# z from raw fp32 weights, signs kept through the triangular solve, later query taps, six more weight buffers and half-by-half last products in an eight-core encoder block

## The edit

Six edits:

1. **z from raw weights.** Blocks 24 to 27 (NATIVE) get no hi and lo. PE multiplies the raw fp32 block by h_own, a new fp32 copy of the own tokens' h (DVE adds hi and lo once, stage "own"): 8 fp32 matmuls in place of 24 f32r ones. The four raw buffers come free when PE has multiplied, not when lo is made; SP waits for that (multiplied).
2. **Signs.** The diagonal blocks are copied as they are; Y holds minus the inverse (diagonal -1, solve subtracts), and the sign is taken back in the copies behind it (TTc to aT_all, T64); Ns is copied without the factor. The copy of the last head's diagonal blocks goes from POOL to ACT, as does the first "spread", one step earlier. SOLVES_AT is 3 a step in place of 4 and 2; the taps of value features 2 and 3 run 4 steps earlier in the table; ACT empties value jobs 3 and 4 after the first Ns copies.
3. **conv_q.** DVE only empties PSUM in the step; norm, taps and so the silu come a step later (finish_query), behind R.
4. **Six more raw buffers** (MORE_AT): memory that attention, values and y leave free; blocks 56, 57, 58, 61, 62 and 68 go there first, then all 17 are used in turn. The three gains become three buffers, two of them loaded later from ACT's queue.
5. **Last products by half.** proj(0) goes ahead of the downs; down(9) and down(10) are done for the left half, then for the right; the first residual comes after the left half.
6. **Last norm.** The second column half of ple is done in two quarters of 256 columns; hi of the last two blocks, 134 and 135, is made after the first 1/rms; the last squares, products and gains go by quarter.

The diff, cut to its core:

```diff
-SOLVES_AT = {15: 1, 16: 4, 17: 4, 18: 4, 19: 4, 20: 4, 21: 2, 22: 2, 23: 2, 24: 2, 25: 1}
+SOLVES_AT = {15: 1, 16: 3, 17: 3, 18: 3, 19: 3, 20: 3, 21: 3, 22: 3, 23: 3, 24: 3, 25: 2}
-SILUS_AT = (24, 24, 38, 40)
+SILUS_AT = (24, 24, 39, 40)
...
+RAW = EARLY_RAW + WIDE_RAW
+MORE_AT = tuple(FIRST_LATE + n for n in (4,5,6,9,10,16))
...
+NATIVE = {n for n, _, _ in JOBS[Z_JOB].pieces}
...
+                elif last in NATIVE:
+                    sp.wait_ge(multiplied, BLOCK_MARK[last])
...
-                    if name == "diag":
+                    if name == "diag" and n < B_HEADS - 1:
...
-                            g.tensor_scalar(Lc[quarter(q), n::B_HEADS, :], aT_all[quarter(q), n::B_HEADS, quarter(q)],
-                                            -1.0, None, ALU.mult)
+                            g.tensor_copy(Lc[quarter(q), n::B_HEADS, :], aT_all[quarter(q), n::B_HEADS, quarter(q)])
...
                     if name == "diag" and n == B_HEADS - 1:
 
+                        act.wait_ge(aT_made, B_HEADS)
+                        for q in range(4):
+                            last = A(Lc[quarter(q), n::B_HEADS, :], aT_all[quarter(q), n::B_HEADS, quarter(q)], ACT.Copy)
+                        last.then_inc(diag_made, 1)
...
+            def finish_query(j):
+
+                f = JOBS[j].feature
+                dve.drain()
+                TTs(cq[:, :], cq[:, :], rstd[:, S - Q_COLS:S], ALU.mult)
+                taps_of_query(qb[:, f - FEATS, :], cq[:, :], f).then_inc(conv_made, 1)
...
+                if n in NATIVE:
+                    pe.wait_ge(own_made, 1)
+                    pe.wait_ge(raw_loaded[raw_slot(n)], 16 * (RAW_BEFORE[n][1] + 1))
+                    last = mm(bank_of(j), h_own[:, k, :], raw[raw_slot(n)][:, half_of(part)], start=first, stop=end)
...
-            ahead.to(last_block(("ple", 0), HALF))
-            for c in range(2):
-                job_done(dve, ("down", GROUPS - 1, c))
-                residual(c, pair_b[:, half_of(c)], 1)
+            ahead.to(last_block(("down", GROUPS - 1, 1)))
+            job_done(dve, ("down", GROUPS - 1, 0))
+            dve.wait_ge(gain_loaded[1], 16)
+            residual(0, pair_b[:, half_of(0)], 1)
+            ahead.to(last_block(("proj", 1)))
+            job_done(dve, ("down", GROUPS - 1, 1))
+            residual(1, pair_b[:, half_of(1)], 1)
...
+            for c in range(2):
+                for v in (GROUPS - 2, GROUPS - 1):
+                    pe.wait_ge(hidT_lo, v + 1)
+                    stream(("down", v, c), hidT[v % 2], pair_b[:, half_of(c)], begins=False, ends=v == GROUPS - 1)
```

More of the change, by code:

```diff
@@ L216, in mark_before @@
     return JOB_MARK[LAST_OLD] if n == FIRST_IN_OLD else BLOCK_MARK[W_BEFORE[n]]
+NATIVE = {n for n, _, _ in JOBS[Z_JOB].pieces}
+MADE = [sum(1 for m in range(n + 1) if m not in NATIVE) for n in range(N_BLOCKS)]
 def makeable(b):
@@ L338, in stages @@
     for r in range(ROUNDS):
-        put(r0 - 1 + 2 * r, "spread", r)
+        put(r0 - (1 if r else 2) + 2 * r, "spread", r)
         for n, name in enumerate(("n32", "u32", "n64", "u64")):
@@ L349, in stages @@
     last = c0 + 3 * (TILES - 1)
+    put(last - 3, "own")
     put(last - 1, "kq")
@@ L357, in stages @@
     put(ATTENTION0 - 1, "score")
-    return [sorted(at.get(n, []), key=lambda stage: stage[0] == "taps") for n in range(ATTENTION0)]
+    return [sorted(at.get(n, []), key=lambda stage: (stage[0] == "taps") - (stage[0] == "spread")) for n in range(ATTENTION0)]
 STAGES = stages()
@@ L487, in hybrid_block @@
         junk = at("junk", [P, D], f32, 104 * K)
-        gains = at("gains", [P, 3, D], f32, 128 * K)
+        gains = [at(f"gain{n}", [P, D], f32, o * K) for n, o in enumerate((144, 0, 4))]
         xg = at("xg", [P, D], f32, 140 * K)
@@ L634, in to @@
                 while self.next <= min(last, N_BLOCKS - 1):
-                    self.make(self.next)
+                    if self.next not in NATIVE:
+                        self.make(self.next)
                     self.next += 1
@@ L1025, in _ @@
             round_half(mT[0], 1, pair_b[:, half_of(1)], mT_ready, 2, mT_hi)
+            job_done(act, ("branch_a", 1))
+            for n in range(1, 3):
+                act.dma_start(gains[n][:, :], gains_d[:, n, :]).then_inc(gain_loaded[n], 16)
             def squares(n, c):
@@ L1308, in _ @@
                         biased(0)
+                for j in ENDED[step - 1] if step else ():
+                    if JOBS[j].kind == "conv_q":
+                        finish_query(j)
                 ahead.to(weights_by(step - 1))
@@ L1443, in piece @@
                 first, end = i == 0, i == len(job.pieces) - 1
-                if first or job.pieces[i - 1][0] != n:
+                if (first or job.pieces[i - 1][0] != n) and n not in NATIVE:
                     lo_wait(pe, n)
```

213 lines of the change are left out of this document (142 added, 71 removed).

## The program it belongs to

```python
h = rmsnorm(x, g_mix)
proj = h @ w_in        # q,k,v of A | q,k,v of B before the conv | z | beta | decay | gates a, b
y_a = chunked_band_attention(q_a, k_a, v_a, rel_bias)          # 8 heads of 64, own chunk + 8 before it
c = silu(causal_depthwise_conv(conv_in, conv_w))               # 4 taps over q, k, v of B
o_b = gated_delta_rule(q_b, k_b, v_b, g, beta)                 # 4 heads of 128, scan over the sequence
y_b = rmsnorm(o_b, w_onorm) * silu(z)
merged = sigmoid(gate_a) * (y_a @ w_branch_a) + sigmoid(gate_b) * (y_b @ w_branch_b)
x = x + merged @ w_out
gu = rmsnorm(x, g_ffn) @ w_gate_up
x = x + (silu(gu[:, :2816]) * gu[:, 2816:]) @ w_down
x = x + sigmoid(rmsnorm(x, g_ple) @ w_ple_gate) * (p @ w_ple_proj)
return rmsnorm(x, g_final)
```

## Baseline

| what | value |
|---|---|
| device time, three runs | 483.16, 484.5 (median), 507.0 us |
| profiled execution | 487.53 us |
| span of its slowest core (core 4) | 485.5 us; 2.0 us lie around it |
| spans of the eight cores | 465.5 to 485.5 us |
| mean granted TensorE clock of cores 0 to 7 | 0.973, 0.966, 0.969, 0.982, 0.923, 0.924, 0.963, 0.966 |
| busy share on core 4 | PE 92%, weight load 80%, DVE 72%, ACT 60%, POOL 9% |
| read from HBM | 82.84 MB, 172 GB/s over the span |

### Its profile

How to read it: one execution, slowest core, us unless ns; L and a number is a source line. 1 busy time by engine, 2 the same in 40 slices (tenths; PEclk the granted TensorE clock), 3 DMA queues, 4 the chain that set the end, 5 groups by cost and what they waited for, 6 DMA issues and landing times.

```text
span 485.5 us, 7311 instructions; the slowest of 8 cores (465.5 to 485.5 us)
## 1 busy us (share of the span) xinstructions
PE 446.2 (92%) x2760; PEld 389.4 (80%) x2760; DVE 350.5 (72%) x505; ACT 290.2 (60%) x481; POOL 46.1 (9%) x54
## 2 busy tenths in 40 slices
PE   1999999779999999999999989998889899999893
PEld 1989999779998889999989856787667688888572
DVE  3975746676888964426564978867798899888883
ACT  4924773674204275543424958759478778777685
POOL 0000126553000444000000000000000000000000
PEclk9999999978888888888889989999999999999987
DMA  7812065211112312142622499928799899999931
GB/s 192 317 53 78 9 125 86 45 43 45 34 34 78 114 48 92 42 174 86 207 79 86 129 302 348 354 92 253 264 322 301 299 318 351 346 308 334 342 134 43
DMA packets 22979, 83.86 MB, mean 173 GB/s; under 512 B 2560, under 2 KB 2848, under 8 KB 22816
## 3 DMA queue, kind: packets, MB, share of 16 engines
q1 hardware_dynamic: 21312, 76.43, 46.8%
q10 hardware_dynamic: 1056, 4.87, 3.4%
q0 software_dynamic: 576, 2.10, 2.9%
HBM read 82.84 MB, written 0.54 MB: 172 GB/s over the span
## 4 chain that ended last, share of the span: by engine, by line
PE 56%; DVE 14%; DMA 13%; ACT 7%; issue 5%; POOL 2%; DVEq 2%; ACTq 0%; POOLq 0%; SPq 0%
PE acc L1664 11%; DMA raw<-blocks 9%; PE acc L1468 9%; PE acc L1454 5%; PE pair_a L1468 5%; PE one L1505 4%; DVE w L625 4%; PE pair_b L1664 3%; PE one L1454 3%; PE acc L1462 2%; PE pair_a L1521 2%; PE one L1704 2%; DMA gcb<-gc_rows 2%; DMA x_sb<-x_t 2%; DVE kvb L1133 1%
## 5 line engine op out<-in xcount | busy, mean ns | idle before, releaser
L621 ACT ACTIVATE w<-raw 128x1024 fp32r<-128x1024 f32 x62 | 63.8, 1055 | 38.2 <-DMA raw<-blocks 22.0
L625 DVE TENSOR_TENSOR w<-raw,w 128x1024 fp32r<-128x1024 f32 x62 | 76.2, 1254 | 11.2 <-ACT w L621 10.9
L625 DVE TENSOR_TENSOR wl<-raw,wl 128x1024 fp32r<-128x1024 f32 x54 | 63.9, 1220 | 3.9 <-ACT wl L621 3.8
L1468 PE MATMUL acc<-h_new,w 128*128 128x320 f32 x328 | 57.7, 330 | 0.0
L621 ACT ACTIVATE wl<-raw 128x1024 fp32r<-128x1024 f32 x54 | 54.2, 1055 | 5.1 <-DMA raw<-blocks 4.5
L1468 PEld LDWEIGHTS acc<-h_new,w 128*128 128x128 f32 x328 | 52.7, 207 | 0.1
L1664 PE MATMUL acc<-wl,hT 128*128 128x512 f32 x204 | 50.2, 397 | 0.1
L1664 PEld LDWEIGHTS acc<-wl,hT 128*128 128x128 f32 x204 | 38.4, 191 | 9.4 <-DVE wl L625 0.5
L1133 DVE SCALAR_TENSOR_TENSOR kvb<-convin,params,kvb 128x1024 f32<-128x1024 f32 x24 | 33.0, 1374 | 8.0 <-ACT kvb L853 6.4
L1468 PE MATMUL pair_a<-h_new,w 128*128 128x320 f32 x184 | 31.2, 325 | 0.0
L1468 PEld LDWEIGHTS pair_a<-h_new,w 128*128 128x128 f32 x184 | 29.4, 205 | 0.0
(11 more groups left out here) (281 smaller groups left out, 883.5 us busy)
## 6 DMA issues: line engine op xcount, KB each, us to landing
raw<-blocks SPq DMA_DIRECT2D x136, 512.0 KB, 8.8
x_sb<-x_t SPq DMA_DIRECT2D x8, 512.0 KB, 11.7
bias<-bias ACTq DMA_DIRECT2D x4, 640.0 KB, 7.5
gcb<-gc_rows POOLq DMA_DIRECT2D x4, 512.0 KB, 9.0
gains<-gains ACTq DMA_DIRECT2D x1, 1536.0 KB, 13.2
x_res<-x_own ACTq DMA_DIRECT2D x1, 512.0 KB, 5.4
out<-out_sb SPq DMA_DIRECT2D x2, 256.0 KB, 2.2
consts<-consts SPq DMA_DIRECT2D x1, 324.0 KB, 15.8
```

The source lines that it names most:

```text
L621: nc.scalar.activation(w_part(n, 0), raw_block(n), ACT.Copy).then_inc(hi_made, 1)
L625: nc.vector.tensor_tensor(w_part(n, 1), raw_block(n), w_part(n, 0).bitcast(f32), ALU.subtract).then_inc(lo_made, 1)
L1468: last = mm(bank_of(j)[:, :job.width], w_part(n, a)[:, part * P:(part + 1) * P], h, start=(first and a + b == 0), stop=(end and a == 1))
```

## Expected

PE's waits on core 6, and the low clock behind them, were taken as the bound. Terms -3.7 - 1.3 - 2.7 - 0.5 - 2.2 = -10.4 made 483.7 into 473.3, with 2.0 around it 475.3, median 474.5 us; range 467 to 482.

## Timing with the edit

Change in run time: -1.5%.

The changed kernel takes 477.56 us (median of four runs, 476.1 to 477.85) where the kernel before, on the same chip, takes 485.37 (median of four, one of 507.0). The ratio is 0.985, with a 95% interval of 0.980 to 0.990: 7.4 us faster (5.1 to 9.6), within 2%. Ratios are of the fast runs alone, here without the one of 507.0 us. Measured once more in five rounds it is 0.985 again, [0.981, 0.989]. The forecast was 474.5; the median lies halfway between it and rival 1 (480.5).

What follows compares the result with a forecast made beforehand.

Steps and rivals of the forecast that it cites:

- rival 1: Waits only move: ACT still late for Ns, gate's wait still loses the clock; -4.0, 480.5 us; chance 0.21.
- Gate and clock: First to last score: shorter wait for gate_sb keeps PE's clock up; -2.7 us, bounds 0 and -6.4.
- z's +1.5: z as eight fp32 products costs PE 1.5 us more (+0.9 to +3.5), covered by its wait for gate_sb.
- Signs and inverse: Inverse in the scan: earlier solve, shorter PE waits for Ns, less low clock; -3.7 us, bounds 0 and -7.2.
- conv_q and z: Scan: R ahead of norm and taps, -1.3 us; z in fp32, +1.5 us, taken as hidden in the gate's wait.
- Buffers and end: Six more buffers in the FFN, -0.5 us; reordered last products and last norm, -2.2 us.
- rival 3: A denser PE gets clock 0.81: FFN +15 us (489.5), or 300 to 448 us +35 (509); chance 0.06.
- Rival 4: z's buffers delay SP's issue, block 39 lands 3 us later, gate's wait not shortened; 479.8 us, chance 0.06.
- 6.2 without the gate: Gain forecast without the gate's term: 7.7 us, or 6.2 if z's 1.5 has no wait to hide in.

Runs made afterwards that it cites:

- experiment 1: Changed kernel with z back in three f32r passes: ratio to the kernel before 0.986; changed kernel with the last two bias loads three steps later: 0.972.
- experiment 4: Changed kernel with conv_q as before, norm, taps and silu of the query back in their own step: ratio to the kernel before 0.988.
- experiment 3: Changed kernel, one edit each: diagonal copies on POOL, 0.983; value taps one step ahead of their silu, 0.986; last two value silus a step earlier, 0.980.
- experiment 2: Kernel before with only the two late bias loads issued three steps later, none of the six edits: ratio to the kernel before 0.988.

## Review

### Why the prediction was right, and where it was wrong

**Gate and clock: the step that failed.** "So z's extra shortens the wait and does not move the gate." The second half holds: request to landing is as long as before, with z long or short (experiment 1). The first half holds in the mean of the cores, where the wait falls from 2.9 to 2.1 us, and fails on the cores that count: the waits after are 0 to 3.6 us by core, 3.5 on cores 2 and 7, and 4.4 on the slowest core of the run taken again. The forecast took one core's wait, 3.5, less 1.5, and set it between three rows of one execution. But in every execution with the early loads the cores differ by 2.6 to 5.0 us here, and the kernel's time is set by a core with a long wait and a low clock behind it: in both traces of the changed kernel the slowest core has the longest stretch of scores. There the term is 0 or a little above (38.2 before, 39.1 and 39.9 after), not -2.7: rival 1's half on the gate, and the larger part of what is missing. The price of the low clock was sized rightly: without waits the scores take 29.5 to 30.5 us on every core, with a wait of 3.5 some 36 to 39.

The step also has an error of its own in the sum. PE waits for the gate between the first and the last score; so the 35.2 of core 7, from which -2.7 is taken, has the shorter wait in it. To call z's +1.5 hidden in that shorter wait as well counts it twice. By its own rows the sum is -8.9.

What the forecast looked past is the cause of the late block. It said that "other transfers still stand in the queue then", and did not ask which, or whether they had to. The bias loads are in the trace of before too; moving them alone is worth about what the whole change is.

**Signs and inverse: right in mechanism, too large.** -3.7 forecast, -1.9 and -2.8 measured. The solve's microsecond came, 3.7 to 2.7. The wait for Ns fell from 2.8 + 1.2 to at most 1.2 in all, as the forecast wanted, and for the reason that it read first from the earlier trace rows: the query's silu stands behind the Ns copy now (experiment 4; with edit 3 undone the rest of the change gives 0.4 us on this stretch). What was missed is a third wait, for the fourth value silu, 1.0 to 2.1 us: the forecast counted what moves out of the way of Ns, not what edit 3 puts in the way of the silu behind. The clock that it counted as gain can be lost again behind that wait, 13.7 us at half on cores 4 and 7. Nor were the early taps a cause of the gain (experiment 3). The factor's removal on Ns and the value copies behind Ns were not tried by themselves.

**conv_q and z: right on the scan.** conv_q 1.5 by its undoing against 1.3, with R's waits replaced by two of 0.7 for w__90; what the edit does on the inverse stands above. Eight products of z take 2 x 3.60 = 7.2 us, 0.90 each; before 6.00. On the scan they cost 1.4 against 1.5. That 0.8 comes back behind the scan was not foretold.

**Buffers and end: right.** FFN -0.7 against -0.5. The end -2.0 against -2.2, with the waits where they were put.

**Not foretold.** 0.4 us more between the last score and the FFN. With z split it is 52.1 again (52.5, before 52.1), so it goes with z: in all z costs about 1.0 on these stretches, not 1.5. And no core stood at 0.81 in the FFN: all are at 1.00 from 300 to 430 us, rival 3 did not come. Rival 4 did not either: block 39 lands 12.6 us behind the end of the scan, and 12.8 in the run taken again, where it was 13.9 before.

So of the -8.9 that its rows give, the gate's 2.7 did not come on the slowest cores and the inverse lacks 0.9 to 1.8; 0.5 came in addition on z. That leaves -5 to -6, at the small end of the interval of the times (-5.1 to -9.6, their middle -7.4); the some 2 us up to the middle are not placed. The median lies in the range of 467 to 482 because the range took in rival 1, no gain at the gate at all, and not because the sum came out. That 6.2 without the gate meets the 6.3 of experiment 2 is partly luck: there the inverse gives 2.2 of its 3.7, and 1.4 come between the scan and the last score, where the forecast without the gate had nothing.

### What to carry to other kernels

When an engine waits for a late block, list each transfer under way in that window, from every queue, and ask of each whether it is needed by then; a load that is due much later and is issued early can cost more than the work that waits. A wait that differs by core from 0 to 4 us is forecast by its longest case, since the slowest core sets the time. And when one edit makes an item late on an engine, look at what stands behind that item in the engine's stream, also where another edit put it.

### What the runs showed of the hardware that was not expected

- Four copies of 32 x 256 take POOL 1.70 us as plain copies and 3.56 us as a multiplication by a constant, 0.43 against 0.89 each; the transpose behind them starts 1.9 and 3.7 us after the last aT_all.
- An fp32 product of 128 x 512 comes to 0.90 us (eight records of 592 ns in 3.60 us for four products), between the 0.86 of the earlier trace rows and the 1.18 of two records that do not overlap.
- Two loads on another engine's queue, 1.31 MB, delayed a block of the first queue by 4.4 us in the mean of the cores (20.7 against 16.3 from request to landing).
- Granted clock behind a wait of PE is not a matter of the wait alone: 2.9 us cost none on one core, 1.8 us cost 6.8 us at half clock on another.
